# A transformer block on 8 cores: the loads of k = 1 move from SP's DMA queue to ACT's

**Profile.** One profiled execution on the slowest core, in us unless ns is written; L12 is line 12 of the kernel. 1 busy time (PEld: TensorE's weight loads), 2 busy tenths in 40 slices (PEclk: granted clock), 3 DMA queues, 4 the chain that ended last, 5 costly groups with the idle time before them and its releaser, 6 DMA issues.

```text
span 735.1 us, 7262 instructions; the slowest of 8 cores (726.8 to 735.1 us)
## 1 busy us (share of the span) xinstructions
PE 584.9 (80%) x2999; PEld 267.7 (36%) x2999; DVE 200.3 (27%) x415; ACT 107.0 (15%) x191; POOL 22.9 (3%) x35
## 2 busy tenths in 40 slices
PE   9999999999969488998986676666676675757575
PEld 7788846635424222332222222222222222212122
DVE  4987411599999511010000000000000000000002
ACT  5554431333130000010100000000000000000001
POOL 0000002042010000000000000000000000000000
PEclk9999999999988678888879999999999999999999
DMA  8999989999999999999999999999999999999981
GB/s 218 292 267 348 332 292 323 338 340 338 341 331 341 335 326 340 344 341 342 331 343 340 346 341 333 340 341 338 342 331 340 340 346 342 323 343 342 341 258 45
DMA packets 45328, 236.62 MB, mean 322 GB/s; under 512 B 6480, under 2 KB 15824, under 8 KB 18544
## 3 DMA queue, kind: packets, MB, share of 16 engines
q1 hardware_dynamic: 44224, 233.85, 95.0%
q10 hardware_dynamic: 864, 1.72, 0.8%
q0 software_dynamic: 208, 0.59, 0.4%
HBM read 235.56 MB, written 0.52 MB: 321 GB/s over the span
## 4 chain that ended last, share of the span: by engine, by line
DMA 50%; PE 33%; DVE 13%; SPq 1%; issue 1%; ACT 1%; DVEq 0%
DMA ring<-w_U 29%; DMA ring<-w_d 19%; PE acc L982 19%; PE side L918 5%; DVE tmp L145 3%; PE turn L918 3%; PE acc L918 3%; DVE own L146 2%; DMA w_raw<-w_u 2%; DVE own L148 2%; PE turn L1141 1%; PE side L1074 1%; DVE power L329 1%; DVE b_tmp L330 1%; PE side L1060 1%
## 5 line engine op out<-in xcount | busy, mean ns | idle before, releaser
L982 PE MATMUL acc<-ring,xg 128*64 128x512 f32 x1024 | 254.4, 644 | 73.7 <-DMA ring<-w_U 73.1
L982 PEld LDWEIGHTS acc<-ring,xg 128*64 128x64 f32 x1024 | 81.8, 146 | 227.6 <-issue 226.4
L982 PE MATMUL acc<-ring,m_t 128*64 128x512 f32 x352 | 88.3, 647 | 42.0 <-DMA ring<-w_d 40.5
L886 DVE SCALAR_TENSOR_TENSOR s_c<-s_b,turn 128x256 f32<-128x256 f32 x11 | 4.6, 421 | 237.4 <-ACT s_b L607 237.4
L982 PEld LDWEIGHTS acc<-ring,m_t 128*64 128x64 f32 x352 | 29.8, 147 | 99.2 <-issue 97.5
L891 DVE TENSOR_TENSOR x<-x,turn 128x512 f32<-128x512 f32 x2 | 1.4, 688 | 129.5 <-PE turn L1141 129.5
L982 PE MATMUL acc<-ring,mrg 128*64 128x512 f32 x128 | 34.1, 700 | 1.5 <-DVE mrg L876 1.5
L530 ACT ACTIVATE g_sb<-acc 128x512 f32<-128x512 f32 x9 | 5.4, 595 | 189.8 <-PE acc L982 189.8
L530 ACT ACTIVATE g_sb<-acc,col 128x512 f32<-128x512 f32 x11 | 7.6, 687 | 172.4 <-PE acc L982 170.9
L658 DVE TENSOR_TENSOR w_low<-w_raw,wk_hi 128x1024 fp32r<-128x1024 f32 x16 | 19.6, 1226 | 18.5 <-ACT wk_hi L481 16.4
L918 PE MATMUL side<-wk_hi,xk_hi 128*128 128x512 f32 x64 | 20.2, 392 | 0.6 <-ACT wk_hi L481 0.5
(11 more groups left out here) (203 smaller groups left out, 526.7 us busy)
## 6 DMA issues: line engine op xcount, KB each, us to landing
ring<-w_G SPq DMA_DIRECT2D x44, 1024.0 KB, 33.6
ring<-w_U SPq DMA_DIRECT2D x44, 1024.0 KB, 34.1
ring<-w_d SPq DMA_DIRECT2D x42, 1024.0 KB, 34.0
ring<-w_g SPq DMA_DIRECT2D x32, 1024.0 KB, 12.2
ring<-w_o SPq DMA_DIRECT2D x16, 1024.0 KB, 24.8
ring<-w_q SPq DMA_DIRECT2D x8, 1024.0 KB, 19.3
ring<-w_b SPq DMA_DIRECT2D x8, 1024.0 KB, 17.9
ring<-w_a SPq DMA_DIRECT2D x8, 1024.0 KB, 19.0
```

Of the source, the lines that this page charges most:

```text
L982: ins = mm(acc[nb % 2][rows, :], still[job[0]][:, k, :], k_tiles(ring[PLACE[u]], NB)[:, j, :], start=k == 0, stop=k == kt - 1)
```

**Old kernel.**

| what | value |
|---|---|
| median of 3 runs | 732.51 us (731.21 to 734.73) |
| the profiled execution, its own time | 736.85 us |
| its span (slowest core) | 735.1 us |
| spans of the 8 cores | 726.8 to 735.1 us |
| PE, DVE, ACT, POOL busy | 80%, 27%, 15%, 3% of the span |
| DMA moved | 236.62 MB, mean 322 GB/s |
| SP's queue (q1), ACT's queue (q10) | 233.85 MB, 1.72 MB |
| chain that ended last | DMA 50%, PE 33%, DVE 13% |
| loads of k = 1: x (two), w_u | 224 KB and 32 KB, 512 KB |

**Reference program.**

```python
h = rms_norm(x, norm1_g[l])
proj = h @ w_in[l]              # 2048 channels in
u = proj[..., OFF_U:OFF_Q]      # 1024 columns: w_u
...
merged = gate_a * (y_a @ w_a[l]) + gate_b * (y_b @ w_b[l])
x = x + merged @ w_o[l]
h2 = rms_norm(x, norm2_g[l])
x = x + (jax.nn.silu(h2 @ w_gate[l]) * (h2 @ w_up[l])) @ w_down[l]
```

**Patch.** SP leaves out group 1. ACT issues its three transfers, behind `lam` and `vecs`, which were on its queue already, and before ScalarE's first wait. They signal the same semaphores as before, and everything that reads them is unchanged.

```diff
@@ SP: loads of x and w_u
             for g, (k0, n, _, _) in enumerate(GROUPS):
                 if k0 >= 12:
                     sp.wait_ge(k_done, k0 - 10)
+                if g == 1:
+                    continue
                 sp.dma_start(x_raw[g][:, :, TOK:], x_t[:, k0:k0 + n, 0:T - TOK]).then_inc(x_here[g], 16)
                 sp.dma_start(x_raw[g][:, :, 0:TOK], x_t[:, k0:k0 + n, T - TOK:]).then_inc(x_here[g], 16)
@@ ACT: start
             act.dma_start(lam[:, 0:3, :], lam_p).then_inc(lam_here, 16)
             act.dma_start(vecs[:, :], vecs_p).then_inc(vecs_here, 16)
+            act.dma_start(x_raw[1][:, :, TOK:], x_t[:, 1:2, 0:T - TOK]).then_inc(x_here[1], 16)
+            act.dma_start(x_raw[1][:, :, 0:TOK], x_t[:, 1:2, T - TOK:]).then_inc(x_here[1], 16)
+            act.dma_start(w_raw[1][:, :, :], weights["u"][:, :, P:2 * P].rearrange("c p n -> p c n")).then_inc(w_here[1], 16)
 
             act.wait_ge(lam_here, 16)
```

**Estimate beforehand.** It took the opening stage as bound by TensorE once data are there, and DMA as the limit much later. +1.1 us for the start and -0.5 us for the hole at k = 2 took 732.5 to 733.1 us, range 730.2 to 736.8.

**Outcome.** New time over old: 1.0049, so close to no change.

| | before | after |
|---|---|---|
| time, median of 6 runs | 732.73 us (731.21 to 734.95) | 736.87 us (735.87 to 738.46) |
| ratio | | 1.0049, 95% interval 1.0035 to 1.0064 |
| span of the profiled execution (slowest core) | 735.1 us | 735.3 us |
| moved by SP's and ACT's queue | 233.85 and 1.72 MB | 233.06 and 2.51 MB |

The kernel became slower by 0.49%, or 3.6 us. The two spans are nearly the same because the profiled execution of before took 736.85 us, more than any of its 6 timed runs; the spans of single profiled executions don't resolve this difference, and what follows reads the opening of the trace instead.

What follows compares the result with a forecast made beforehand.

Steps and rivals of the forecast that it cites:

- A shift of u's end is a shift of the end, nearly one to one: Opening stage to kernel end: late transfers need ring slots TensorE has read, so its shift carries nearly one to one.
- Half of the 768 KB land ahead of k = 0 and cost 1.4 us, less 0.3 us for holes filled, so 1.1 us: Start of k = 0: two queues share evenly at 283 GB/s, a second fills DMA holes; start +1.1 us.
- TensorE's wait of 0.5 us for the weight of k = 2 is saved: Opening stage at k = 2: a later start and an earlier weight both close TensorE's 0.51 us hole; -0.5 us.
- TensorE's clock stays at full speed: First products on k = 0: the sum had no clock term; half clock appeared only in the slower case, 5.7 us.
- The sum: Whole kernel: +1.1 us for the start, -0.5 us for the hole at k = 2, so +0.6 us.
- the way to a slower outcome: Opening: all 2.8 us go ahead of k = 0, TensorE drops to half clock, 5.7 us; 740.5 us; slower by over 0.5%: 0.12.
- Within 0.5%: Whole time: the forecast's middle outcome, no change that matters, chance 0.83.

**Why the prediction was right in its verdict, and which step of it failed.**

The change sent x and w_u of k = 1 (768 KB) on ACT's DMA queue from the start, while SP's queue brought k = 0. The main cause of the 3.6 us that it cost (ratio 1.0049, 1.0035 to 1.0064) is that k = 1 travels ahead of parts of k = 0, which TensorE needs first; a drop of TensorE's clock after the longer idle time adds to it. Over the 8 cores, of a single profiled execution each, the second half of w_u of k = 0 came at 10.65 us in place of 7.67, TensorE's first product at 9.80 in place of 7.06, and its last product for u at 101.93 in place of 97.97.

- **A shift of u's end is a shift of the end, nearly one to one: right.** With the loads of k = 1 issued only after k = 0, u ended 14.5 us late and the time was 14.6 us longer (12.7 to 16.5). With the queues as before and TensorE held up by 20 more warm-up products, u ended 2.6 us late and the time was 2.1 us longer (0.7 to 3.4). With 10 more, u ended 0.6 us late and the time was 2.2 us longer (0.8 to 3.5), too wide an interval to say much for so small a shift. The change's 4.0 us of u stand against 3.6 us of time.
- **Half of the 768 KB land ahead of k = 0 and cost 1.4 us, less 0.3 us for holes filled, so 1.1 us: this term failed.** It was 2.7 us at TensorE's start. On core 6, when k = 0 was complete, 0.54 of the 0.79 MB of k = 1 had moved on ACT's queue, not half, and SP's queue had moved another 0.14 MB more than it had before at that point; at 200 GB/s, and not the 283 GB/s that I took from a later stretch, these 0.68 MB are the 3.4 us by which k = 0 came late on this core. No holes were filled. The share of 0.59 of the first 7 us that I read as holes holds 1.7 us in which no transfer has begun to move; from 1.7 to 7 us the engines were at 0.78 before, on core 3, and at 0.82 after, on core 6. And the bytes moved by a fixed time hardly differ: by 10.8 us 1.92 MB before and 1.83 MB after, in the mean of the 8 cores. The Trainium skill, "DMA: Bandwidth & Descriptors", section "Issuing engines are not separate DMA queues", says that transfers begun by several engines run on the same 16 DMA engines, interleave, and save only the time to issue them; these totals agree. So the second queue hardly slows the stream; it changes what moves first. With the same three transfers issued after k = 0, TensorE starts at 7.67 us. The delay goes with the bytes that have moved when k = 0 is complete. With x of k = 1 alone on ACT's queue, a third of the bytes, 0.33 MB more had moved and the second half of k = 0 came 1.5 us late; with the change it was 0.62 MB and 3.0 us. What sets how much of each queue moves by then was not found out.
- **TensorE's wait of 0.5 us for the weight of k = 2 is saved: it went, but it was smaller, and other waits took its place.** I had read it from the slowest core alone. Over the 8 cores the wait at k = 2 was 0.16 us in the mean (0.34 to 0.51 us on three cores, none on the others), and after the change it was gone on all. But TensorE's idle time between its first and last product for u stayed nearly what it was, 0.6 us before and 0.5 us after: three cores now waited 0.9 to 1.7 us for the second half of k = 0 or for k = 1.
- **TensorE's clock stays at full speed: this failed too.** The sum has nothing for it; only the way to a slower outcome has it, with half speed for all of k = 0, 5.7 us. It was partly there. On all 8 cores it did fall below full in the first products, after TensorE had idled for 2.1 to 5.4 us, where before none did: 0.66 granted from 12.5 to 16 us on core 6, a mix of the levels of 1.2 and 2.4 GHz. From first to last product u took 92.1 us in place of 90.9, 1.2 us more where I had reckoned 0.5 us less, and as the waits didn't grow this is the clock. Cores that had no wait in that time, in all the kernels measured, took 89.6 to 90.0 us for u at a granted clock of 1.00 from 6 to 20 us, 91.0 to 91.4 us at 0.88 and 92.1 to 92.4 us at 0.76; the change had six cores at 0.88 and two at 0.76, so by my estimate about 1.7 us for the clock, of which shorter waits gave a little back. In the whole time this was not resolved: the change with 8 more warm-up products kept the clock at 1.00 on four cores, but waited longer for its loads, and its ratio, 1.0040 (1.0020 to 1.0059), can't be told from the change's.

So the sum should have read +2.7 us for the start and +1.2 us for the stretch from first to last product, the 4.0 us by which u ended late, and not +1.1 and -0.5. The likeliest time, 733.1 us, was 3 us too low. The ratio applied to 732.51 us gives 736.1 us, near the top of the range (736.8); the median of the runs, 736.87 us, lies a hair above it. "Within 0.5%", to which I gave 0.83, holds by the ratio's middle, 1.0049, and its interval reaches past it. That it held was luck: the reasoning made it 0.1%, and with the terms as they were measured it stood on the edge.

**What to carry to other kernels.**

Where the first transfers set the start, a second queue didn't bring the bytes sooner here; it changed their order, and what was put on it early went partly ahead of what is needed first. Count the bytes that will have moved when the first needed tile is complete, at the rate of that stretch, before and after. And don't put an urgent transfer late on a second queue beside a deep backlog on the first.

**What the runs showed of the hardware.**

- A transfer issued on ACT's queue while SP's was backed up got far less than half of the engines: 14.7% and 18.1% of their time against 83.2% and 79.9%, and 596 and 732 packets against 1964 and 1712. Its 512 KB took 16.5 us from issue to landing; the same load on SP's queue, in its place, took 8.4 us on the same core of the kernel before. The Trainium skill, "DMA: Bandwidth & Descriptors", section "Queues, rings and completion order", has each DMA engine take turns between its queues by packets. The profile's counts can't be held against that: its entries for the loads of x and w_u are single rows of 256 to 1792 bytes, and how many of them make one turn no run shows. The cause of the small share stays open.
- When ACT's transfers were issued early, beside the first ones of SP, its share was much larger: 26.0% of the engines' time against 48.0% by 10.8 us.
- With the loads as before and 20 more warm-up products TensorE, held up at full clock until all data were there, did u in 89.6 us from first to last product, against 90.9 us before: the holes of the kernel before are worth 1.3 us in all.
